# Prompt attention values: high and low halves of one group side by side in the stationary operand

**Trace summary.** The page is one execution under the profiler, slowest core; times in us unless marked ns, Lnnn a source line. Parts: engine busy times, 40 slices in busy tenths (PEclk is TensorE's granted clock), DMA queues, the critical chain, the costliest instruction groups (busy, mean ns, idle before and its releaser), DMA issues. The chain is left out here.

```text
span 1796.2 us, 31405 instructions
## 1 busy us (share of the span) xinstructions
PE 1636.2 (91%) x12602; PEld 1588.8 (88%) x12602; DVE 993.3 (55%) x1523; ACT 707.0 (39%) x1292; POOL 390.7 (22%) x814
## 2 busy tenths in 40 slices
PE   8997899987879999999987998697999999999976
PEld 8997777867879999999987998697899999999876
DVE  3344566764586435535556594747853454355562
ACT  4344475852344224314334337323442342243341
POOL 4620242440253002102222000011620120021220
PEclk9999798988989999999998999898999999999998
DMA  7743000042212222222221222131222222222211
GB/s 259 125 141 138 1 1 1 1 165 90 66 47 95 83 83 95 83 82 95 93 84 46 83 83 71 63 115 38 70 94 84 83 94 84 83 94 93 82 48 62
DMA packets 39946, 148.01 MB, mean 82 GB/s; under 512 B 6304, under 2 KB 6320, under 8 KB 39360
## 3 DMA queue, kind: packets, MB, share of 16 engines
q1 hardware_dynamic: 33264, 121.26, 21.3%
q0 software_dynamic: 6544, 24.81, 4.1%
HBM read 140.57 MB, written 9.10 MB: 83 GB/s over the span
## 5 line engine op out<-in xcount | busy, mean ns | idle before, releaser
L1755 PE MATMUL PS<-XH,HI 128*128 128x272 f32 (+1 forms) x1936 | 411.9, 294 | 50.4 <-DVE XL L1092 21.4
L1755 PE MATMUL PS<-XH,LO 128*128 128x272 f32 (+1 forms) x1936 | 405.4, 291 | 0.0
L1755 PE MATMUL PS<-XL,HI 128*128 128x272 f32 (+1 forms) x1936 | 405.1, 291 | 0.0
L1755 PEld LDWEIGHTS PS<-XH,HI 128*128 128x128 f32 x1936 | 310.8, 192 | 55.4 <-DVE LO L447 22.5
L441 ACT ACTIVATE HI<-RAW 128x1024 fp32r<-128x1024 f32 x223 | 235.4, 1057 | 315.5 <-PE PS L1755 287.2
L1755 PE MATMUL PS<-GH,HI 128*128 128x272 f32 (+1 forms) x1504 | 321.0, 295 | 32.2 <-DVE GL L1092 11.9
L447 DVE TENSOR_TENSOR LO<-RAW,HI 128x1024 fp32r<-128x1024 f32 x223 | 277.6, 1246 | 103.6 <-ACT HI L441 103.3
L1755 PE MATMUL PS<-GH,LO 128*128 128x272 f32 (+1 forms) x1504 | 315.8, 292 | 0.0
L1755 PE MATMUL PS<-GL,HI 128*128 128x272 f32 (+1 forms) x1504 | 315.1, 291 | 0.0
L1755 PEld LDWEIGHTS PS<-XL,HI 128*128 128x128 f32 x1936 | 309.4, 191 | 0.1
L1755 PEld LDWEIGHTS PS<-XH,LO 128*128 128x128 f32 x1936 | 308.1, 191 | 0.0
(11 more groups left out here) (358 smaller groups left out, 2028.3 us busy)
## 6 DMA issues: line engine op xcount, KB each, us to landing
RAW<-in_w_stream SPq DMA_DIRECT2D x223, 512.0 KB, 3.3
ARENA<-in_cache_cmp POOLq DMA_DIRECT2D x32, 128.0 KB, 3.1
out_win_old<-in_win_copy POOLq DMA_DIRECT2D x1, 4064.0 KB, 17.9
X<-in_x SPq DMA_DIRECT2D x4, 544.0 KB, 7.1
X<-in_x POOLq DMA_DIRECT2D x1, 2176.0 KB, 9.1
out_y<-X POOLq DMA_DIRECT2D x1, 2176.0 KB, 6.9
ARENA<-in_cache_sel POOLq DMA_DIRECT2D x16, 128.0 KB, 2.6
ARENA<-in_cache_win POOLq DMA_DIRECT2D x4, 512.0 KB, 6.0
```

What stands on the lines that cost most here:

```text
L1755: ins = mm(PS[0:rows, b + h, 0:width], w[:, 0:rows], cols(x, x0 + n, h), start=first, stop=last)
```

**Timings so far.**

| what | value |
|---|---|
| time, median of 3 runs | 1801.91 us (1800.66 to 1803.6) |
| profiled execution: its own time, its span | 1797.82 us, 1796.2 us |
| mean granted TensorE clock | 0.955 |
| TensorE busy (whole span) | 1636.2 us (91%) |
| VectorE busy | 993.3 us (55%) |
| ScalarE busy | 707.0 us (39%) |
| GpSimd busy | 390.7 us (22%) |
| prompt attention, 195 to 388 us: TensorE / VectorE / ScalarE busy | 176.59 / 132.86 / 127.01 us |

**Reference program.**

```python
o_c = jnp.einsum('bghqc,bcgd->bqghd', p_c, vc)     # compressed blocks
o_s = jnp.einsum('bghqk,bgqkd->bqghd', p_s, v_sel)  # selected blocks
o_w = jnp.einsum('bghqw,bwgd->bqghd', p_w, vw)      # window
return g[..., 0:1] * o_c + g[..., 1:2] * o_s + g[..., 2:3] * o_w
```

**Patch.** For one head group, the 64 columns of high values and the 64 of low values stand beside each other in the stationary operand. One pass with the high probabilities then gives high by high in one half of the rows and low by high in the other; the second pass, with the low probabilities, also uses both. ScalarE copies one half out to SBUF, VectorE adds the other, and the split into high and low follows from the sum one unit later. The compressed values (`cmp_values`) are laid out likewise. TensorE is now held by `os_ready` (the sum) where it was held by `ot_lo`.

```diff
-            def out_hi(n):
-                act.wait_ge(pv_done, n + 1)
-                s.activation(heads_of(XH3, n), sums_of(n), ACT.Copy).then_inc(ot_hi, 1)
+            def out_low_part(n):
+                act.wait_ge(pv_done, n + 1)
+                s.activation(merged(n), sums_of(n, 1), ACT.Copy).then_inc(op_took, 1)
+
+            def out_hi(n):
+                act.wait_ge(os_ready, n + 1)
+                s.activation(heads_of(XH3, n), merged(n), ACT.Copy).then_inc(ot_hi, 1)
...
                 if u % 4 == 0 and n >= 2:
+                    out_low_part(n - 2)
+                if u % 4 == 1 and n >= 2:
                     out_hi(n - 2)
...
+            def out_sum(n):
+                dve.wait_ge(op_took, n + 1)
+                v.tensor_tensor(merged(n), sums_of(n, 0), merged(n), ALU.add).then_inc(os_ready, 1)
+
             def out_lo(n):
                 dve.wait_ge(ot_hi, n + 1)
-                sub_lo(heads_of(XL3, n), sums_of(n), heads_of(XH3, n), ot_lo)
+                sub_lo(heads_of(XL3, n), merged(n), heads_of(XH3, n), ot_lo)
...
                 if u % 4 == 0 and n >= 2:
+                    out_sum(n - 2)
+                if u % 4 == 1 and n >= 2:
                     out_lo(n - 2)
...
                 for e in range(2):
-                    for m, (v0, pc) in enumerate(((0, hi), (256, hi), (0, lo))):
-                        mm(at[:, :, e, :], VCZ[:, v0 + P * e:v0 + P * e + P],
+                    v0 = P * (2 * e + gg)
+                    for m, pc in enumerate((hi, lo)):
+                        mm(at[:, :, e, :], VCZ[:, v0:v0 + P],
...
                 for x in range(lo, hi):
                     r, kt = blocks[x]
-                    vs = slice(r * SEQ + kt * P, r * SEQ + kt * P + P)
-                    for m, (vv, pt) in enumerate(((VH, PTSH[n % 2]), (VL, PTSH[n % 2]), (VH, PTSL[n % 2]))):
-                        ins = mm(at, vv[:, vs], pt[:, r, kt, :], start=False, stop=x == len(blocks) - 1 and m == 2)
+                    v0 = P * (2 * (4 * r + kt) + gg)
+                    for m, pt in enumerate((PTSH[n % 2], PTSL[n % 2])):
+                        ins = mm(at, VHL[:, v0:v0 + P], pt[:, r, kt, :], start=False, stop=x == len(blocks) - 1 and m == 1)
```

More of the change, by code:

```diff
@@ L161, in carve @@
             return views, at
-        sizes = [8192, 1024, 192, 256, 256, 192, 16, 128, 2048, 1024, 1024, 1024]
-        (CACHE, VM, KS, QS, KC, GT, GS, _, KT4, KR, XPR, VH_), at = carve(0, sizes)
+        sizes = [8192, 1024, 192, 256, 256, 192, 16, 128, 1024, 1024, 2048, 1024]
+        (CACHE, VM, KS, QS, KC, GT, GS, _, KR, XPR, KT4, VH_), at = carve(0, sizes)
         (W2, AT, HS, HPR, GTC), _ = carve(at, [256, 578, 1024, 128, TOK])
-        at_kcz, at_kt4 = sum(sizes[:7]), sum(sizes[:8])
+        at_kcz, at_kr, at_kt4 = sum(sizes[:7]), sum(sizes[:8]), sum(sizes[:10])
         KKH = over("KKH", RAW_AT, 0, 2048).rearrange("p (g k) -> p g k", g=2)
-        KKL = over("KKL", ARENA_AT, at_kt4 + 2048, 2048).rearrange("p (g k) -> p g k", g=2)
-        VH, VL = over("VH", ARENA_AT, at_kt4 + 4096, 1024), over("VL", ARENA_AT, at_kt4 + 1024, 1024)
+        KKL = over("KKL", ARENA_AT, at_kr, 2048).rearrange("p (g k) -> p g k", g=2)
+        VHL = over("VHL", ARENA_AT, at_kt4 + 1024, 2048)
+        V84 = VHL.rearrange("p (b y d) -> p b y d", b=8, y=4)
+        OSUM = nc.alloc_sbuf_tensor_at("OSUM", [P, KT * TOK], F32, offset=GH_AT - 4 * OPW)[:, :]            .rearrange("p (k t) -> p k t", k=KT)
+        VH8, VL8 = V84[:, :, 0:4:3, :], V84[:, :, 1:3, :]
         SC, ZERO = KT4[:, 0:512], SMALL[:, 499:500]
@@ L267, in build @@
         sc_done, sc_masked, pc_ready = sem("sc_done"), sem("sc_masked"), sem("pc_ready")
+        op_took, os_ready = sem("op_took"), sem("os_ready")
         s_done, negmax_ready, p_ready = sem("s_done"), sem("negmax_ready"), sem("p_ready")
@@ L341, in scores_of, with sums_of, merged @@
             return both if r is None else both[:, r, :]
-        def sums_of(n):
-            gg = group(n)[2]
-            return PS[64 * gg:64 * gg + 64, 6 + n % 2, :].rearrange("p (j t) -> p j t", j=4)
+        def sums_of(n, x):
+            row = 64 * (group(n)[2] ^ x)
+            return PS[row:row + 64, 6 + n % 2, :].rearrange("p (j t) -> p j t", j=4)
+        def merged(n):
+            return heads_of(OSUM, n)
         def heads_of(x, n):
@@ L770, in _ @@
                     s.activation(GT, PS[:, 5, 64:256], ACT.Copy).then_inc(w2_took, 1)
-                    s.activation(VH.rearrange("p (h c) -> p h c", h=2), PS[:, 6:8, :], ACT.Copy).then_inc(tr_took, 1)
+                    act.wait_ge(kv_out, 32)
+                    s.activation(VH8, PS[:, 6:8, :].rearrange("p h (b g d) -> p (h b) g d", d=HD, g=2), ACT.Copy).then_inc(tr_took, 1)
                 if n == 4:
@@ L790, in _ @@
                     for r in range(4):
-                        ins = s.activation(VCZ[32 * r:32 * r + 32, 64 * r:64 * r + 64],
+                        ins = s.activation(VCZ[32 * r:32 * r + 32, P * r + HD * (r % 2):P * r + HD * (r % 2) + HD],
                                            PS[32 * r:32 * r + 32, 5, 64 * (r % 2):64 * (r % 2) + 64], ACT.Copy)
@@ L849, in _ @@
                     cmp_exp(CMP_MASK_AT[u])
+            out_low_part(14)
             out_hi(14)
+            out_low_part(15)
             out_hi(15)
@@ L1186, in _ @@
                     dve.wait_ge(kv_out, 32)
-                    hv = lambda ap: ap.rearrange("p (h c) -> p h c", h=2)
-                    sub_lo(hv(VL), PS[:, 6:8, :], hv(VH), qk_lo)
+                    sub_lo(VL8, PS[:, 6:8, :].rearrange("p h (b g d) -> p (h b) g d", d=HD, g=2), VH8, qk_lo)
                 if n == 5:
@@ L1199, in _ @@
             for r in range(4):
-                v.tensor_tensor(VCZ[32 * r:32 * r + 32, 256 + 64 * r:320 + 64 * r],
+                v.tensor_tensor(VCZ[32 * r:32 * r + 32, P * r + HD - HD * (r % 2):P * r + P - HD * (r % 2)],
                                 PS[32 * r:32 * r + 32, 5, 64 * (r % 2):64 * (r % 2) + 64],
-                                VCZ[32 * r:32 * r + 32, 64 * r:64 * r + 64].bitcast(F32), ALU.subtract).then_inc(qk_lo, 1)
+                                VCZ[32 * r:32 * r + 32, P * r + HD * (r % 2):P * r + HD * (r % 2) + HD].bitcast(F32), ALU.subtract).then_inc(qk_lo, 1)
             dve.wait_ge(consts_ready, 1)
@@ L1292, in _ @@
                     cmp_scale(CMP_SCALE_AT[u])
+            out_sum(14)
             out_lo(14)
+            out_sum(15)
             out_lo(15)
@@ L1877, in cmp_values @@
                 if n >= 2:
-                    pe.wait_ge(ot_lo, n - 1)
+                    pe.wait_ge(os_ready, n - 1)
                 if n in (6, 7):
                     pe.wait_ge(sc_masked, n - 3)
-                jq = group(n)[1] // 4
+                jq, gg = group(n)[1] // 4, group(n)[2]
                 at = PS[:, 6 + n % 2, :].rearrange("p (b e t) -> p b e t", b=2, e=2)
@@ L1884, in cmp_values @@
                 for e in range(2):
-                    for m, (v0, pc) in enumerate(((0, hi), (256, hi), (0, lo))):
-                        mm(at[:, :, e, :], VCZ[:, v0 + P * e:v0 + P * e + P],
+                    v0 = P * (2 * e + gg)
+                    for m, pc in enumerate((hi, lo)):
+                        mm(at[:, :, e, :], VCZ[:, v0:v0 + P],
                            pc.rearrange("p (b t) -> p b t", b=2), start=m == 0 and e == 0, stop=False)
             def values(n, quarter):
-                at = PS[:, 6 + n % 2, :]
+                at, gg = PS[:, 6 + n % 2, :], group(n)[2]
                 blocks = [(r, kt) for r in range(2) for kt in range(group(n)[0] + 1)]
@@ L1994, in _ @@
                 values(15, quarter)
-            pe.wait_ge(ot_lo, 15)
+            pe.wait_ge(os_ready, 15)
             other_scores(0)
-            pe.wait_ge(ot_lo, 16)
+            pe.wait_ge(os_ready, 16)
             other_scores(1)
```

**Estimate beforehand.** TensorE was taken to bound the prompt's attention, with ScalarE and VectorE close behind. Eight pairs of groups at about 0.55 us net gave 4.4 us less: 1801.9 - 4.4 is 1797.5 us, range 1788 to 1806.

**Outcome.** New time over old: 1.0091, so slower.

The changed kernel takes 1816.9 us (median of 4 runs, 1814.54 to 1818.76), the kernel before beside it 1801.29 us: ratio 1.0091, interval 1.0078 to 1.0104. It is slower by 15.6 us, outside the predicted range and on the other side.

A forecast was written before the change was run, and what follows sets the result against it.

The forecast's parts named there:

- removed TensorE work counts only until ScalarE and VectorE bind: Prompt's attention: TensorE has no gap, ScalarE (8.95, 7.68 of 10 us) and VectorE (8.37, 7.42) stand close behind.
- The saving was bounded at 22 us: Attention's value passes: 80 removed at 0.23 us give 18.4 us, compressed values about 3.7; together 22 us, an upper limit.
- TensorE sets the pace in groups with few key blocks: Attention, while TensorE multiplies the long group before: most of the gain, about 1.5 us a group after the added step.
- the second meeting costs 0.6 to 1 us more than the passes give in groups with many key blocks: Attention's output step: ScalarE and VectorE run in lockstep with little slack, so these groups gain nothing.
- The strongest way to the other side: Attention: second meeting costs 1.4 us in all 16 groups, 22.4, plus 5 for clock; about 1807 us; slower by over 0.2%: 0.24.
- Its other 5 us: Attention: TensorE, idle more often, drops to half clock in one more stretch of 10 us, taking some 5 us more.

**Why the prediction was wrong.**

The change made the kernel slower by 15.6 us (1801.29 to 1816.9 us, ratio 1.0091, interval 1.0078 to 1.0104), where 4.4 us less was forecast. The main cause is the second meeting of ScalarE and VectorE in the output step (ScalarE copies and VectorE adds, and a unit later ScalarE splits and VectorE subtracts): VectorE's program order puts each meeting ahead of the maximum that the coming exponentials need. It costs about 23 us, against about 8 us that two passes instead of three save; with only the maximum moved ahead of both meetings the kernel took 1797.21 us.

- **That removed TensorE work counts only until ScalarE and VectorE bind: right.** The saving was bounded at 22 us. With the two passes and the kernel before's output step (the half with the low values left out) the kernel took 1792.74 us (0.9961 of before, 0.9937 to 0.9986), and the attention 194.6 instead of 202.8 us. That is 8.2 us of the 22. With a third pass put back into the changed kernel, the attention took 219.1 instead of 217.6 us: beside the second meeting the passes are worth 1.5 us.
- **That TensorE sets the pace in groups with few key blocks, for a net gain of about 1.5 us in each even after the added step: this step failed first.** From the kernel before to the changed one, the seven groups of that kind whose length the trace gives became 0.4 us longer on average. Without the second meeting, an early group of that kind gained 1.2 us (10.63 to 9.44), and a late one nothing (9.60 us in both kernels). TensorE was as busy as the forecast had read: in four late groups of both kinds, at a granted clock of 1.00, for 38.34 of 38.35 us. But ScalarE and VectorE were not a little behind it; they were at nearly the same pace. Without the third pass the four groups took 38.15 us, with the maximum moved ahead in the kernel before 38.30 us, and only with both, the second meeting included, 36.91 us. The Trainium skill, "Perfetto Trace Analysis", section "Identifying the Most-Contended Engine", says that matmul busy time is no good measure of how close TensorE is to its roofline, and points to the weight loads' busy share and to the share of its peak rate that is used. The trace has the two apart, 33.63 us of weight loads beside the 38.34; but a room of that size did not show as time when ScalarE and VectorE were relieved with three passes in place.
- **That the second meeting costs 0.6 to 1 us more than the passes give in groups with many key blocks, and leaves most of the gain in the others: mis-sized.** Adding it to the two-pass kernel lengthened the attention from 194.6 to 217.6 us, 23.0 us, or 1.44 for each of 16 groups on average, and in both kinds: an early group with few key blocks went from 9.44 to 10.57 us, one with many from 10.69 to 12.12. The forecast had read up to 1.4 us from the distances of one group, but counted on most of the gain being left after it in the groups with few key blocks. That the size fitted so well is in part luck: in the group that was read, 0.58 us was ScalarE waiting for TensorE's transposes.
- **What makes it cost is its place, not its work.** With every instruction of the change kept and only the maximum moved ahead of the sum and the low split, the kernel took 1797.21 us (0.9972 of before, 0.9957 to 0.9987), the attention 194.3 us, and ScalarE's exponentials waited 12.9 us for the maximum instead of 40.0. The copy's and the sum's busy time, 16 times 0.59 and 0.70 us or about 21 us, fits into gaps. The Trainium skill, "Perfetto Trace Analysis", section "Tensor Engine Instruction (MATMUL, LD_WEIGHTS)", says that ScalarE and VectorE work strictly first in, first out. By that, a maximum behind a waiting sum waits too; the trace agrees, as the maximum began 0.03 us after the sum's 0.70 us ended, after a stop of 0.45 us for ScalarE's copy.
- **The strongest way to the other side, about 1807 us, had the right mechanism.** It took 22.4 us for the meetings, measured 23.0. But it credited the passes with the full 22 us, where 8.2 came; 23.0 less 8.2 is the 14.8 us by which the attention grew. Its other 5 us, from a lower TensorE clock, are not needed for that. A drop did come: from 325 to 335 us the changed kernel had a granted clock of 0.83, and the group there took 12.55 us, beside 11.21 us with a third pass put back and a clock of 1.00. But in the four late groups at 1.00 in both kernels the second meeting took 38.15 to 43.72 us, 1.39 us for each; by an estimate from these, 16 groups make 22.3 of the 23.0 us, which leaves little for the clock.

Moving the maximum ahead in the kernel before gained nothing that can be told (1799.91 us, ratio 0.9994, 0.9978 to 1.0009): there ScalarE's wait moved from the maximum to TensorE's transposes. So the order did not count while TensorE had three passes, and counted for 19.7 us with two passes and two meetings; two passes with one meeting and the maximum first were not run.

**What to carry to other kernels.**

Where two engines work in turns within a loop, cost a new hand-over between them by what it puts ahead of the instruction that the other engine waits for, in every pass of the loop, and not by its busy time. Put such a step behind the value that the loop needs next: here that reordering alone turned 15.6 us of loss into a gain of 0.28%. An engine that is busy without a gap can have a second bound at the same pace right behind it, and then relieving either alone gains next to nothing: four late groups took 38.35 us, 38.15 and 38.30 us with one of the two relieved, and 36.91 us with both. Look at the distance between the same steps in the loop with and without each.

**What was not expected of the hardware.**

TensorE kept its full granted clock (1.00, the level of 2.4 GHz) in late windows of the changed kernel where it was busy for only 6.92 and 7.27 of 10 us (365 to 375 and 345 to 355 us). In an earlier window of the same kernel, where it was busy for more of the time, the granted clock was 0.83:

```profile
325.00:335.00 10.00, 8.27 (x43) 6.93 (x42) 7.70 (x16) 6.85 (x21) 4.46 (x7) 0.83 0.00 0
345.00:355.00 10.00, 7.27 (x45) 5.62 (x44) 8.14 (x17) 8.02 (x25) 4.51 (x8) 1.00 0.00 0
```

In that window TensorE stood for 1.73 us, waiting for VectorE's low part, and soon after it passes of 512 columns started 0.43 us apart (half clock, 1.2 GHz), where at full clock it is 0.23. In the window from 345 to 355 us it stood for 1.10 and 1.60 us, and the clock stayed at 1.00. The forecast had feared a drop to half clock for such gaps. It came in places and not in others, and the busy share of a window does not tell them apart here.
